# Softmax and mLSTM row sums by plain float32 matmuls, with changed passages between stages, in an encoder block

## The edit

The row sums are taken from the unsplit float32 sums: the fold and the splits on VectorE go, the ones are float32, and attention's two halves are two matmuls that accumulate. In mLSTM one matmul replaces two. Besides, the passages between stages are changed: the last tile of q and k is turned one projection group earlier; eight projection units are moved from the later slots of mLSTM to behind its first two scores; the first chunk of `aT` and the first branch weights are loaded during mLSTM into tiles of their own; the late half computes the mLSTM branch of the first output tile for all three chunks first, then the attention branch; VectorE instead of GpSimd splits `aT`; and ScalarE keeps the last normalised tile after the first FFN gate instead of before it. Allocation orders follow.

```diff
@@ norm_and_qkv, TensorE
-            fill.run(pe, 2 * KD)
+            fill.run(pe, KD)
             turn_qk(NT - 1)
             fill.run(pe, KD * A_GROUPS - fill.begun)
@@ attention
-        ones = sb("att_ones", [P, 2], F32R)
+        ones = sb("att_ones", [P, 2])
...
-            def fold(u):
-                dve.wait_ge(added_up, FIRST[u + 1])
-                dve.tensor_tensor(s_f[:, :], acc[:, u % 2, 0:CH], acc[:, u % 2, CH:2 * CH], ALU.add).then_inc(folded, 1)
...
-                dve.tensor_copy(s_hi[:, :], s_f[:, :]).then_inc(fold_hi, 1)
-                dve.wait_ge(fold_hi, u + 1)
-                dve.tensor_tensor(s_lo[:, :], s_f[:, :], s_hi[:, :].bitcast(F32), ALU.subtract).then_inc(fold_split, 1)
...
             def sums(u):
-                pe.wait_ge(fold_split, u + 1)
+                pe.wait_ge(added_up, FIRST[u + 1])
                 if u:
                     pe.wait_ge(normed, u)
                 for qb in range(4):
-                    cols = slice(qb * P, (qb + 1) * P)
-                    pe.matmul(pD[:, 2 * qb:2 * qb + 2], s_hi[:, cols], ones[:, :], start=True, stop=False)
-                    last = pe.matmul(pD[:, 2 * qb:2 * qb + 2], s_lo[:, cols], ones[:, :], start=False, stop=True)
+                    for a in range(2):
+                        q0 = a * CH + qb * P
+                        last = pe.matmul(pD[:, 2 * qb:2 * qb + 2], acc[:, u % 2, q0:q0 + P], ones[:, :],
+                                         start=a == 0, stop=a == 1)
                 last.then_inc(summed, 1)
@@ mlstm
-        DUE = units_by_slot(fill.groups * KD - START - 2 * TAIL, len(ITEMS), front=10) + [2] * TAIL
+        DUE = units_by_slot(fill.groups * KD - START - 2 * TAIL, len(ITEMS), front=18) + [2] * TAIL
...
+                if x == NI:
+                    sp.dma_start(k.early_a[:, :, :], k.aT.rearrange("(a p) t -> p a t", p=P)[:, :, cut(0)])\
+                      .then_inc(k.early_in, 16)
+                    for w, part in ((k.w_attn_o, 0), (k.w_mlstm_o, 1)):
+                        sp.dma_start(k.early_wb[:, part * (MW // P):(part + 1) * (MW // P), :],
+                                     w.rearrange("(t p) n -> p t n", p=P)[:, :, 0:P]).then_inc(k.early_in, 16)
...
-            def split_sums(j):
-                dve.wait_ge(added_up, last_of(j) + 1)
...
-                dve.tensor_copy(s_hi[:, :, :], w_sum[:, j % 2, :, :]).then_inc(sum_hi, 1)
-                dve.wait_ge(sum_hi, j + 1)
-                dve.tensor_tensor(s_lo[:, :, :], w_sum[:, j % 2, :, :], s_hi[:, :, :].bitcast(F32),
-                                  ALU.subtract).then_inc(sum_split, 1)
+            def keep_num(j):
                 dve.wait_ge(weighed, last_of(j) + 1)
...
             def denominators(j):
-                pe.wait_ge(sum_split, j + 1)
+                pe.wait_ge(added_up, last_of(j) + 1)
...
-                        pe.matmul(out, s_hi[:, d, cols], ones[:, :], start=True, stop=False)
-                        last = pe.matmul(out, s_lo[:, d, cols], ones[:, :], start=False, stop=True)
+                        last = pe.matmul(out, w_sum[:, j % 2, d, cols], ones[:, :], start=True, stop=True)
...
-            project(DUE[0] - 6)
+            project(DUE[0] - 14)
             prepare(0)
             project(6)
             pe.wait_ge(fixed, 2)
             scores(0)
             scores(1)
+            project(8)
@@ late_half, ScalarE
-                keep_hi(t)
+                    keep_hi(t)
...
+                if f == 0:
+                    keep_hi(NT - 1)
@@ late_half, VectorE, before the loop over output tiles
-            m_lo(0)
-            split_wb(0)
-            dve.wait_ge(a_hi_done, 1)
-            dve.tensor_tensor(X_lo[:, 0:KB, cut(0)], a_chunk(0), X_hi[:, 0:KB, cut(0)].bitcast(F32),
-                              ALU.subtract).then_inc(a_split0, 1)
-            m_lo(1)
-            m_lo(2)
+            split_first_wb(1)
+            m_lo(0, slice(0, KB // 2), 1)
+            m_lo(0, slice(KB // 2, KB), 2)
+            m_lo(1, slice(0, KB), 3)
+            split_first_wb(0)
+            m_lo(2, slice(0, KB), 4)
+            a_lo(0)
+            a_lo(1)
+            mix(0, 0)
+            a_lo(2)
+            split_wb(1)
+            mix(0, 1)
+            mix(0, 2)
@@ late_half, TensorE
+            pe.wait_ge(wb_split, 1)
+            for c in range(NCH):
+                for kt in range(KB):
+                    if c == 0 and kt % 2 == 0:
+                        pe.wait_ge(mT_split, 1 + kt // 2)
+                    elif kt == 0:
+                        pe.wait_ge(mT_split, c + 2)
+                    branch(0, c, 1, kt)
+            pe.wait_ge(wb_split, 2)
+            for c in range(NCH):
+                pe.wait_ge(a_split, c + 1)
+                for kt in range(KB):
+                    last = branch(0, c, 0, kt)
+                last.then_inc(product, 1)
+            for f in range(1, KD):
...
```

More of the change, by code:

```diff
@@ L641, in attention @@
         acc = sb("p_sum", [P, 2, 2 * CH])
-        s_f, s_hi, s_lo = sb("p_fold", [P, CH]), sb("p_fold_hi", [P, CH], F32R), sb("p_fold_lo", [P, CH], F32R)
         o_half, o_sum, o_out = sb("o_half", [H2, CH]), sb("o_sum", [H2, 2, CH]), sb("o_out", [H2, 2, CH])
@@ L664, in attention @@
         added_up, weighed = sem("p_added"), sem("weighed")
-        folded, fold_hi, fold_split = sem("p_folded"), sem("fold_hi"), sem("fold_split")
         summed, inverted, widened = sem("p_summed"), sem("inverted"), sem("r_widened")
@@ L802, in _ @@
             pool.wait_ge(fixed, 1)
-            pool.memset(ones[:, :].bitcast(F32), 1.0).then_inc(fixed, 1)
+            pool.memset(ones[:, :], 1.0).then_inc(fixed, 1)
             pool.wait_ge(fixed, 2)
@@ L808, in _ @@
                     if u >= 2:
-                        pool.wait_ge(folded, u - 1)
+                        pool.wait_ge(summed, u - 1)
                     pool.tensor_copy(acc[:, u % 2, :], probs[:, i % 2, :]).then_inc(added_up, 1)
@@ L908, in keep_lo @@
                                   ALU.subtract).then_inc(lo_done, 1)
-            def fold(u):
-                dve.wait_ge(added_up, FIRST[u + 1])
-                dve.tensor_tensor(s_f[:, :], acc[:, u % 2, 0:CH], acc[:, u % 2, CH:2 * CH], ALU.add).then_inc(folded, 1)
-                dve.wait_ge(folded, u + 1)
-                if u:
-                    dve.wait_ge(summed, u)
-                dve.tensor_copy(s_hi[:, :], s_f[:, :]).then_inc(fold_hi, 1)
-                dve.wait_ge(fold_hi, u + 1)
-                dve.tensor_tensor(s_lo[:, :], s_f[:, :], s_hi[:, :].bitcast(F32), ALU.subtract).then_inc(fold_split, 1)
             def add_halves(u):
@@ L984, in _ @@
                     normalise(u)
-                for u in ending(i):
-                    fold(u)
                 for g in ended_before(i):
@@ L1145, in mlstm @@
         v_hi, v_lo = sb("mv_hi", [P, NT, MD], F32R), sb("mv_lo", [P, NT, MD], F32R)
-        ones = sb("m_ones", [P, 2], F32R)
+        ones = sb("m_ones", [P, 2])
         w_all = sb("w_all", [P, RING, CH])
@@ L1149, in mlstm @@
         w_sum = sb("w_sum", [P, 2, 2, CH])
-        s_hi, s_lo = sb("w_sum_hi", [P, 2, CH], F32R), sb("w_sum_lo", [P, 2, CH], F32R)
         num = sb("h_num", [P, 2, CH])
@@ L1170, in mlstm @@
         cleared, added_up = sem("w_sum_cleared"), sem("w_sum_added")
-        sum_hi, sum_split, den_done, den_read = sem("w_sum_hi_s"), sem("w_sum_split"), sem("den_done"), sem("den_read")
+        den_done, den_read = sem("den_done"), sem("den_read")
         copied_f, copied_b, steps = sem("copied_f"), sem("copied_b"), sem("m_steps")
@@ L1312, in add_up @@
                     if j >= 2:
-                        pool.wait_ge(sum_split, j - 1)
+                        pool.wait_ge(den_done, j - 1)
                     pool.memset(w_sum[:, j % 2, :, :], 0.0).then_inc(cleared, 1)
@@ L1454, in keep_lo @@
                                   w_hi[:, x % RING, cols].bitcast(F32), ALU.subtract).then_inc(lo_done, 1)
-            def split_sums(j):
-                dve.wait_ge(added_up, last_of(j) + 1)
-                if j:
-                    dve.wait_ge(den_done, j)
-                dve.tensor_copy(s_hi[:, :, :], w_sum[:, j % 2, :, :]).then_inc(sum_hi, 1)
-                dve.wait_ge(sum_hi, j + 1)
-                dve.tensor_tensor(s_lo[:, :, :], w_sum[:, j % 2, :, :], s_hi[:, :, :].bitcast(F32),
-                                  ALU.subtract).then_inc(sum_split, 1)
+            def keep_num(j):
                 dve.wait_ge(weighed, last_of(j) + 1)
@@ L1532, in _ @@
                 for j in after(x, SUMS):
-                    split_sums(j)
+                    keep_num(j)
                 for j in after(x, DENOMINATOR):
@@ L1668, in late_half @@
             sb = allocate(tokens)
-            U_hi, U_lo = (sb(f"branch_{s}_f32", [P, KD, TOK]) for s in ("hi", "lo"))
             uv_hi, uv_lo = sb("wv_hi_f32", [P, D]), sb("wv_lo_f32", [P, D])
             sb("gate_raw_f32", [P, D])
```

(104 more changed lines are left out.)

## The computation

```python
h = rmsnorm(x, norm_mix_pre)
aq, ak, av, mq, mk, mv, mo, gate_pre, ga, gm = split(h @ w_in)
a_out = axial_gqa(aq, ak, av, q_norm, k_norm) @ w_attn_o       # p = softmax(s); o = p @ v
m_out = bidir_mlstm(mq, mk, mv, mo, gate_pre, b_if, mlstm_norm) @ w_mlstm_o
#   den = sum(W, -1) + ...;  h = num / max(|den|, exp(-mt))
merged = sigmoid(ga) * a_out + sigmoid(gm) * m_out
x = x + rmsnorm(merged @ w_out, norm_mix_post)
h = rmsnorm(x, norm_ffn_pre)
gate, val = split(h @ w_up)
y = (gelu(dwconv_centred(gate, conv_w, conv_b)) * val) @ w_down
x = x + rmsnorm(y, norm_ffn_post)
```

## Where the time went without the edit

| what | value |
|---|---|
| time, median of 3 runs | 2466.5 us (2463.71 to 2469.17) |
| time of the profiled execution | 2471.83 us |
| its span, first to last instruction | 2470.0 us |
| TensorE (PE) busy | 2360.0 us, 96% |
| VectorE (DVE) busy | 1636.2 us, 66% |
| ScalarE (ACT) busy | 1059.6 us, 43% |
| GpSimd (POOL) busy | 936.4 us, 38% |
| PE waits for the first mixing (`gated`, L2468) | 4.1 us, once |
| PE waits for `o_sum` (L924) in attention | 6.5 us, 9 times |
| granted clock of TensorE, mean | 0.976 |

### Its profile

One profiled execution on the slowest core, in us unless ns is written; L12 is line 12 of the kernel. 1 busy time (PEld: TensorE's weight loads), 2 busy tenths in 40 slices (PEclk: granted clock), 3 DMA queues, 4 the chain that ended last, 5 costly groups with the idle time before them and its releaser, 6 DMA issues.

```text
span 2470.0 us, 30729 instructions
## 1 busy us (share of the span) xinstructions
PE 2360.0 (96%) x10802; PEld 1939.1 (79%) x10802; DVE 1636.2 (66%) x2105; ACT 1059.6 (43%) x1818; POOL 936.4 (38%) x745
## 2 busy tenths in 40 slices
PE   7989999999979999999699999999999999999998
PEld 6877777778768787777587887888888888888886
DVE  5637887877738776665554555555787787766557
ACT  4426555555526555554311333433433343433344
POOL 3622333233316655554221005111666656555000
PEclk9999999999989999999899999999999999999999
DMA  7874442453265544532656424544333323463353
GB/s 231 234 205 108 121 142 73 125 163 90 81 206 148 169 130 129 160 88 73 222 187 201 136 103 124 147 138 129 92 110 99 111 82 111 167 230 132 103 198 141
DMA packets 369480, 348.15 MB, mean 141 GB/s; under 512 B 25384, under 2 KB 287400, under 8 KB 369328
## 3 DMA queue, kind: packets, MB, share of 16 engines
q1 hardware_dynamic: 364000, 333.09, 44.1%
q10 hardware_dynamic: 5328, 13.11, 1.4%
HBM read 246.59 MB, written 99.53 MB: 140 GB/s over the span
## 4 chain that ended last, share of the span: by engine, by line
PE 49%; DVE 1%; DMA 1%; issue 0%; ACT 0%; POOL 0%; SPq 0%; DVEq 0%; ACTq 0%
PE pFfn L71 13%; PE pFfn L73 13%; PE pFfn L72 13%; PE pY L71 2%; PE pY L73 2%; PE pY L72 2%; PE pB L71 2%; PE pB L72 2%; PE pB L73 2%; PE pHT L2795 0%; DMA o_raw<-aT_scratch 0%; DVE y_sum L2725 0%; DMA o_raw<-mergedT_scratch 0%; DVE y_sum L2727 0%; DVE y_sum L2694 0%
## 5 line engine op out<-in xcount | busy, mean ns | idle before, releaser
L813 POOL TENSOR_TENSOR p_sum<-p_sum,probs 128x1024 f32<-128x1024 f32 x56 | 136.2, 2432 | 250.5 <-ACT probs L823 250.5
L1319 POOL TENSOR_TENSOR w_sum<-w_sum,w_all 128x512 f32<-128x512 f32 (+3 forms) x128 | 151.6, 1184 | 175.6 <-DVE w_all L1446 166.4
L564 DVE TENSOR_TENSOR win_lo<-win_raw,win_hi 128x1024 fp32r<-128x1024 f32 x96 | 131.0, 1365 | 96.9 <-ACT win_hi L558 96.7
L71 PE MATMUL pFfn<-wd_hi,act_hi 128*128 128x512 f32 x462 | 179.8, 389 | 0.6 <-DVE wd_lo L2641 0.6
L73 PE MATMUL pFfn<-wd_lo,act_hi 128*128 128x512 f32 x462 | 179.7, 389 | 0.0
L72 PE MATMUL pFfn<-wd_hi,act_lo 128*128 128x512 f32 x462 | 179.7, 389 | 0.0
L71 PE MATMUL pZ_a<-hT_hi,win_hi 128*128 128x512 f32 x368 | 151.9, 413 | 19.7 <-DMA hT_lo<-hT_lo_scratch 8.8
L71 PE MATMUL pZ_m<-hT_hi,win_hi 128*128 128x512 f32 x368 | 154.4, 420 | 4.8 <-PEq L2893 3.6
L2638 DVE TENSOR_TENSOR act_lo<-act_raw,act_hi 128x768 fp32r<-128x768 f32 x77 | 82.9, 1076 | 104.4 <-ACT act_hi L2360 104.3
L823 ACT ACTIVATE probs<-pS 128x512 f32<-128x512 f32 x160 | 87.2, 595 | 144.4 <-PE pS L1045 143.5
L72 PE MATMUL pZ_a<-hT_hi,win_lo 128*128 128x512 f32 x368 | 148.8, 404 | 0.0
(11 more groups left out here) (388 smaller groups left out, 7132.6 us busy)
## 6 DMA issues: line engine op xcount, KB each, us to landing
win_raw<-in_w_in SPq DMA_DIRECT2D x96, 512.0 KB, 4.0
act_raw<-acts_scratch SPq DMA_DIRECT2D x77, 384.0 KB, 3.1
zT_scratch<-z_st SPq DMA_DIRECT2D x96, 256.0 KB, 4.2
ffn_raw<-in_w_up SPq DMA_DIRECT2D x44, 512.0 KB, 5.2
sig<-zT_scratch SPq DMA_DIRECT2D x16, 768.0 KB, 6.3
ffn_raw_gate<-in_w_up SPq DMA_DIRECT2D x22, 512.0 KB, 3.9
ffn_raw_val<-in_w_up SPq DMA_DIRECT2D x22, 512.0 KB, 5.2
acts_scratch<-act_sums SPq DMA_DIRECT2D x44, 256.0 KB, 2.5
```

What stands on the lines that cost most here:

```text
L71: pe.matmul(out, w_hi, x_hi, start=first, stop=False, **kw)
L564: dve.tensor_tensor(self.w_lo[:, g % 2], self.raw[:, g % 2], self.w_hi[:, g % 2].bitcast(F32), ALU.subtract).then_inc(self.split, 1)
L813: pool.tensor_tensor(acc[:, u % 2, :], acc[:, u % 2, :], probs[:, i % 2, :], ALU.add).then_inc(added_up, 1)
L1319: pool.tensor_tensor(w_sum[:, j % 2, d, cols], w_sum[:, j % 2, d, cols], w_all[:, x % RING, cols], ALU.add).then_inc(added_up, 1)
```

## Forecast, written ahead of the run

TensorE was taken to bound the kernel, busy 2360.0 of 2470.0 us. Savings of about 39 us, less 21 us for attention's float32 matmuls, left 18: 2448 us predicted, range 2432 to 2478.

## Measured

The kernel now needs 1.3% less time.

The changed kernel takes 2434.92 us (2433.41 to 2436.16, 4 runs), the kernel before 2467.84 us (2463.71 to 2469.55, now 4 runs). The ratio is 0.9867, with a 95% interval of 0.9854 to 0.988: some 33 us, or 1.3%, faster.

The account below looks back on a forecast made before the run.

Parts of the forecast that it names:

- The late half: Entry into the late half: 17.0 us wait cut to about 5, saving 12; first mixing 3; FFN start 5.
- the mLSTM sums: mLSTM without VectorE's split: the sums lose most of 7.2 us of waits, saving 6; the matmuls cost nothing extra.
- Attention: Attention's sums: 192 float32 matmuls cost 21 us more; the fold's departure takes about 4 from the 6.5 us o_sum wait.
- The changed passages: Passages between stages: shorter waits at late half, first mixing, attention entry, mLSTM start and FFN start, 29 us in all.
- The price of a plain float32 matmul: TensorE's sums: a float32 matmul costs as much as the float32r pair it replaces, 0.22 us.
- the way to a slower kernel: Float32 matmul at four spacings, 0.44 us: attention pays 63, mLSTM 21, 84 against 39, about 2511 us; slower overall 0.22.
- The entry into attention: Last query tile turned 24 matmuls earlier, its store lands earlier: 7.6 us wait falls to about 4, saving 4.
- The start of mLSTM: Eight projection units after the first mLSTM scores fill most of the 6.4 us wait, saving 5.

## Afterwards

### Why the prediction was right, and where its sizes were off

The change made the kernel 33 us faster, 2434.92 for 2467.84 us. Two things carry that. The late half starts earlier and stalls less: with it put back alone, early loads included, the kernel took 2453.7 us, so it is worth 18.8 us (15.8 if each time is taken by its ratio to the kernel before). And TensorE no longer waits for VectorE's split of the mLSTM sums: with these sums put back alone it took 2449.87 us, so that is worth 15.0 us (14.3 by the ratios). Attention's plain sums gave nothing: with them put back alone it took 2431.51 us, 3.4 less, within what the intervals leave open. The rest, some 3 to 6 us, is left to the earlier turning of q and k and the filler units, which were not tried alone.

The forecast was 2448 us and 18 us of gain, with the right direction and a range that held the time, 3 us inside its lower end. That it came within 13 us of the time is in part luck, for its errors ran against each other. The changed passages were to give 29 us and gave some 20 (2448.8 us with both sums put back, 2468.66 before); the mLSTM sums were to give 6 and gave 15; attention's were to lose 17 and lost about 3.

- *The price of a plain float32 matmul* was taken to be that of the float32r pair it replaces, 0.22 us, so that attention pays 21 us and mLSTM nothing. This held: the trace has 384 passes for attention's 192 matmuls, 16 of them in 1.84 us. The Trainium skill, "FP8 and Floating Point Precision", section "TensorE Precision Notes", counts four passes through the array for true float32. By that an estimate of the price is four spacings, the 0.44 us that the forecast named as the way to a slower kernel; this trace records two passes with a weight load each, and two spacings are the whole price at two columns. For the spacing itself, the Trainium skill, "TensorE: Matmul & The Clock Gate", section "LDWEIGHTS (loading the stationary operand)", gives columns over 1.2, which makes an estimate of 107 ns for 128 columns; the trace agrees with 0.11 us, though where the clock had halved such passes stood 0.21 us apart.
- *The late half* was forecast at 12 us for the entry, 3 for the first mixing and 5 for the start of the FFN, 20 in all. The entry went from 17.0 to 6.1 us, the wait for the first mixing from 4.1 to 1.2, the FFN's wait of 4.8 us went away. With the late half put back alone these three waits were 16.3, 4.1 and 4.8 us again, 17.9 us more than in the changed kernel, and the time rose by 18.8. Right.
- *The mLSTM sums*: the term that left a cost out. The forecast said "the mLSTM sums lose most of 7.2, saving 6". They saved 15.0 us, and 17.3 where attention's sums were put back as well. The forecast had set out that on TensorE only its own work and its waits count, and priced the wait alone. That part was right: over six profiles of the stage, four with plain sums and two with the split waited for, the split costs 6.5 us of idle time by the means. What it put at nothing is the clock behind the waits. Behind a wait of 2.38 us the granted clock went from 1.00 (2.4 GHz) to 0.53 and 0.50 (1.2 GHz), and projection matmuls started 0.43 us apart instead of 0.23. By the same means the stage's 2112 matmuls were busy 436.9 us with the split and 429.7 without, 7.1 us more for the same number of matmuls. The changed kernel against the one with its mLSTM sums put back alone shows 5.5 and 10.3 us for the two parts, but single profiles of the same code differ by some 4 us. The Trainium skill, "TensorE: Matmul & The Clock Gate", section "HAM oscillation — how this bites in real kernels", tells of the same chain from waits to a cold clock, for waits on DMA; here it was a wait on another engine, and the trace shows it behind waits as short as 0.39 us, though not behind each.
- *It was the wait, not VectorE's load*: with the twelve splits kept on VectorE but used by nobody, the kernel took 2434.25 us, as fast as without them, though VectorE was busy for 316 us of the stage instead of 283. Moving TensorE's sums a step later with the split in use did not help (2452.89 us): VectorE then waited 21.3 us for the sums, and TensorE 9.4 us for the next low parts.
- *Attention* was forecast at 21 us of passes less 4 us of wait, a loss of 17. This term was off by the most: with the fold put back alone the kernel was only 3.4 us faster. The passes did cost what was said; the relief was mis-sized. The wait for o_sum went from 6.5 to 0.3 us where 4 were forecast, and a wait of 3.2 us for projection weights in the same stage, which the forecast did not count, went to 0.3. Five profiles with plain sums in attention have 17 to 20 us of idle time in the stage, the two with the fold put back 29.5 and 30.1, which makes 11.6 us of relief by the means. Their busy time is 15.3 us lower with the fold, not 21, but its two profiles, 508.7 and 514.7 us, differ by as much as is missing; that part stays open.
- *The entry into attention* was to save 4 us: the wait went from 7.6 to 5.3 us, 2.3 saved. *The start of mLSTM* was to save 5: the wait of 6.4 us for the scores' buffer went, and a wait of 5.6 us for the next projection weights came. These two waits of mLSTM had one cause, seen on VectorE's timeline of the kernel after (the kernel before has the same wait there, of 5.72 us):

```profile
726.41 0.69 DVE L1438 TENSOR_TENSOR w_all<-w_all,pMS 128x512 f32<-128x512 f32 x1 [2.85 <-PE pMS L73]
731.47 0.17 DVE L1499 TENSOR_SCALAR m_half_gain<-m_gain 128x4 f32<-128x4 f32 x1 [4.37 <-DMA m_gain<-in_mlstm_norm]
731.55 0.29 DVE L1438 TENSOR_TENSOR w_all<-w_all,pMS 128x128 f32<-128x128 f32 x1
...
733.65 1.61 DVE L564 TENSOR_TENSOR win_lo<-win_raw,win_hi 128x1024 fp32r<-128x1024 f32 x1 [0.33 <-ACT win_hi L558]
```

VectorE sits 4.37 us waiting for a small load of gains, and behind it come both the scores' product and the split of the next weights. The filler filled the gap at the one and ran into the other. With the mLSTM sums put back, where mainly the filler tells the stage from that of before, it is 5.1 us shorter (455.7 for 460.85), and 4.0 with both sums put back. That is hardly more than the 4 us by which profiles of the same code differ, so whether the filler gained anything is not shown.

### What to carry to other kernels

Where TensorE is the bound, price a wait by the wait and by the clock behind it: read the granted clock in the stretches that follow, and the lost (1 - clock) x time beside the idle time. A chain through another engine (copy, subtract, signal) in front of a few small matmuls can be worth replacing by matmuls that cost as much as before but need no chain. Before filling a gap with other work, look at what holds up the engine that TensorE waits for; the filler needs that engine too.

### What the runs showed of the hardware

A plain float32 matmul with a 128 x 128 weight and two columns is recorded as two passes, each with its own weight load, 0.11 us apart: 16 passes in 1.84 us, no dearer than a float32r pair.

The granted clock fell from 1.00 to about 0.50 behind most of TensorE's waits for the split, of 0.39 to 2.38 us: five of six in the kernel before, four of six with the mLSTM sums put back. It did not fall behind each, and a wait is not the only way to it: with attention's sums or with the late half put back it fell once in mid-stage with no wait of TensorE in the 7 us ahead. What decides is left open.

The same mLSTM code was busy on TensorE for 427.2 to 431.1 us in four profiles, so single profiles of this stage differ by some 4 us.
